# The tail of a two-layer decoder trunk, rewritten: norms on finished rows, an FFN in two passes, a convolution in four phases

### What does this kernel compute?

```python
def reference(x, c, ...):
    cs = jax.nn.silu(c)
    for i in range(2):
        mod = cs @ ada_w[i] + ada_b[i]
        sh1, sc1, g1, sh2, sc2, g2 = split(mod, 6)
        h = rms_norm(x, norm_mix_g[i]) * (1 + sc1) + sh1
        mix = hybrid_mixer(h, ...) if i == 0 else conformer_conv(h, ...)
        x = x + g1 * mix
        h = rms_norm(x, norm_ffn_g[i]) * (1 + sc2) + sh2
        x = x + g2 * swiglu(h, ffn_w_gate[i], ffn_w_up[i], ffn_w_down[i])
    return rms_norm(x, final_norm_g)

def conformer_conv(h, w1, b1, w_dw, b_dw, ln_g, ln_b, w2, b2):
    a, gt = split(h @ w1 + b1, 2)
    u = causal_depthwise_conv(a * sigmoid(gt), w_dw, b_dw)   # 31 taps
    return silu(layer_norm(u, ln_g, ln_b)) @ w2 + b2

def swiglu(h, wg, wu, wd):
    return (silu(h @ wg) * (h @ wu)) @ wd
```

### What does the change do?

- Each stage now norms, shifts and transposes the rows that it has just finished, and leaves them in one buffer on chip (`hTn`) for the next stage. The inverse root is a power on GpSimd. There are 16 tiles of 128 rows and a halo of 32 rows where there were 17 tiles of 128.
- An FFN is one stage in two passes. The first computes gate and up for all 2816 features, one block of 128 features after the other over all rows, with weights loaded by block into a ring of four. The second is the down product. The hidden values stay on chip.
- The modulation of layer 1 is computed inside the first pass of layer 0's FFN: VectorE weighs 128x256 blocks of the weights, and one product with ones sums the partitions of each.
- The convolution handles rows by phase modulo 4. Products with 0/1 matrices sort the rows into phases; 9 products of 128x128 by 128 columns for each 32 channels and 128 groups of rows do the 31 taps. The result is row-major and stays on chip.
- The layer norm uses VectorE's statistics instructions on rows, and fp32 transposes bring the normed rows back to feature-major. In the output projection the loads go out in another order, and the transposes for the next tile come behind the products of a tile.

```diff
+def _phase_taps(w):
+
+    out = np.zeros((4, 32, 32, 9, 4), np.float32)
+    for q in range(4):
+        for j in range(9):
+            for p in range(4):
+                tap = 30 - 4 * j + q - p
+                if 0 <= tap <= 30:
+                    out[q, :, :, j, p] = w[tap].reshape(32, 32).T
+    return out.reshape(128, 32 * 36)
...
+            def pool_rstd(self, pool, i, n):
+                ss = self.ss[i % 2]
+                pool.wait_ge(*self.sq.at(i + 1))
+                pool.tensor_scalar(ss[0:n, 1:2], ss[0:n, 0:1], 1.0 / D, EPS, ALU.mult, ALU.add).then_inc(*self.var.up())
+                pool.wait_ge(*self.var.at(i + 1))
+                pool.tensor_tensor(ss[0:n, 2:3], ss[0:n, 1:2], mhalf[0:n], ALU.pow).then_inc(*self.rstd.up())
+
+            def dve_scale(self, dve, i, x, n):
+                dve.wait_ge(*self.rstd.at(i + 1))
...
+            NT = len(tiles)
+            NC_ = tiles[-1][0] + tiles[-1][1]
+            pieces = ([(0, HALO)] if l == 0 else []) + [(NC_ - 2048 + i * 512, 512) for i in range(4)]
+            NP = len(pieces)
+            RW = 4
+            with ExitStack() as es:
+                hid = sb(es, "hid", [128, 22, NC_], BF16)
+                Wd = sb(es, "Wd", [128, 22, D], BF16)
+                pgu = pss(es, 6, "pgu")
+                esn = ExitStack()
+                wd_ld = sems.pool_dma()
+                w_ld = sems.pool_dma(RW)
+                gate_mm, up_mm, silu, hid_done = sems.eng(4)
+                wgl, wul, wdl = wv(w_gate[l]), wv(w_up[l]), wv(w_down[l])
+
+                with ExitStack() as esa:
+                    Wgu = sbs(esa, RW, "Wgu", [128, 2, 8, 128], BF16)
+                    sgl = sbs(esa, 3, "sgl", [128, 512])
+                    if modulate:
+                        mw = sb(esa, "mw", [128, 8, 256])
+                        macc = sbs(esa, 3, "macc", [128, 256])
+                        mrow = sb(esa, "mrow", [1, 256])
+                        mvec = sb(esa, "mvec", [1, 2, 256])
+                        p_mod = ps(esa, "p_mod")
+                        mw_ld, mv_ld, mr_st = sems.dma(), sems.dma(), sems.dma()
+                        macc_d, msum_mm, mrow_d = sems.eng(3)
+                    NS = 22 * 4
+                    units = [[divmod(x, 8) for x in range(192 * s // NS, 192 * (s + 1) // NS)] if modulate else [] for s in range(NS)]
...
+                        for ft in range(22):
+                            if ft >= RW:
+                                pool.wait_ge(*up_mm.at((ft - RW + 1) * NP))
+                            cols = slice(ft * 128, (ft + 1) * 128)
+                            pool.dma_start(out=Wgu[ft % RW][:, 0], in_=wgl[:, :, cols]).then_inc(*w_ld[ft % RW].up())
+                            pool.dma_start(out=Wgu[ft % RW][:, 1], in_=wul[:, :, cols]).then_inc(*w_ld[ft % RW].up())
+                            if 4 <= ft < 15:
+                                k = 2 * (ft - 4)
+                                pool.dma_start(out=Wd[:, k:k + 2, :], in_=wdl[:, k:k + 2, :]).then_inc(*wd_ld.up())
...
+                        for ft in range(22):
+                            pe.wait_ge(*w_ld[ft % RW].at(2 * (ft // RW) + 2))
+                            for pi, (c0, n) in enumerate(pieces):
+                                a = ft * NP + pi
+                                if a >= 3:
+                                    pe.wait_ge(*silu.at(a - 2))
+                                for k in range(8):
+                                    m = pe.matmul(pgu[2 * (a % 3)][:, 0:n], Wgu[ft % RW][:, 0, k, :], hT[:, k, c0:c0 + n], start=(k == 0), stop=(k == 7))
+                                m.then_inc(*gate_mm.up())
+                                if a >= 3:
+                                    pe.wait_ge(*hid_done.at(a - 2))
+                                for k in range(8):
+                                    m = pe.matmul(pgu[2 * (a % 3) + 1][:, 0:n], Wgu[ft % RW][:, 1, k, :], hT[:, k, c0:c0 + n], start=(k == 0), stop=(k == 7))
+                                m.then_inc(*up_mm.up())
...
+                        def weigh(b, k):
+                            if k == 0:
+                                dve.wait_ge(*mw_ld.at(b + 1))
+                                if b >= 3:
+                                    dve.wait_ge(*msum_mm.at(b - 2))
+                                dve.tensor_scalar(macc[b % 3], mw[:, 0, :], cs[:, 0:1], 0.0, ALU.mult, ALU.add).then_inc(*macc_d.up())
+                            else:
+                                dve.wait_ge(*macc_d.at(8 * b + k))
+                                dve.scalar_tensor_tensor(macc[b % 3], mw[:, k, :], cs[:, k:k + 1], macc[b % 3], ALU.mult, ALU.add).then_inc(*macc_d.up())
...
+                            for b in range(24):
+                                cols = slice(b * 256, (b + 1) * 256)
+                                if b >= 1:
+                                    sp.wait_ge(*macc_d.at(8 * b))
+                                sp.dma_start(out=mw, in_=awl[:, :, cols]).then_inc(*mw_ld.up())
...
+                        pe.wait_ge(*wd_ld.at(11))
+                        pe.wait_ge(*hid_done.at(A))
+                        for t in range(NT):
+                            c0, n = tiles[t]
+                            for c2 in range(2):
+                                r = 2 * t + c2
+                                if r >= 4:
+                                    pe.wait_ge(*gated.at(r - 3))
+                                for ft in range(22):
+                                    m = pe.matmul(pgu[r % 4][0:n], hid[:, ft, c0:c0 + n], Wd[:, ft, c2 * 512:(c2 + 1) * 512], start=(ft == 0), stop=(ft == 21))
+                                m.then_inc(*down_mm.up())
+                            if not final and t >= 1:
+                                nm.pe_turn(pe, t - 1, tiles[t - 1][1])
+                        if not final:
+                            nm.pe_turn(pe, NT - 1, tiles[NT - 1][1])
...
+                        def product(ct):
+                            for pi, (c0, n) in enumerate(pieces):
+                                a = ct * 5 + pi
+                                if ct % 4 == 0 and pi == 0:
+                                    pe.wait_ge(*w_ld[ct // 4].at(1))
+                                    pe.wait_ge(*w_ld[2 + ct // 4].at(1))
+                                if a >= 2:
+                                    pe.wait_ge(*u_done.at(a - 1))
...
+                        def select(ct):
+                            pe.wait_ge(*u_done.at(5 * ct + 5))
+                            for s in range(5):
+                                r = 5 * ct + s
+                                if r >= 2:
+                                    pe.wait_ge(*sel_out.at(r - 1))
+                                for cg in (range(4) if s == 0 else (s - 1,)):
+                                    for q in range(4):
+                                        lhs = sel[:, cg, 96 - 32 * q:224 - 32 * q]
+                                        if s == 0:
+                                            m = pe.matmul(pse[r % 2][:, cg * 8:(cg + 1) * 8], lhs, u[ct % 2][:, q:HALO:4], start=(q == 0), stop=(q == 3))
+                                        else:
+                                            m = pe.matmul(pse[r % 2], lhs, u[ct % 2][:, HALO + q:TC:4], start=(q == 0), stop=(q == 3))
+                                m.then_inc(*sel_mm.up())
+
+                        def convolve(ct):
+                            pe.wait_ge(*dg_done.at(4 * ct + 4))
+                            pe.wait_ge(*sel_out.at(5 * ct + 5))
+                            for g4 in range(4):
+                                r = 4 * ct + g4
+                                if r >= 2:
+                                    pe.wait_ge(*v_done.at(r - 1))
+                                for cg in range(4):
+                                    for j in range(9):
+                                        x0 = 8 + 128 * g4 - j
+                                        m = pe.matmul(pcv[r % 2][:, cg * 128:(cg + 1) * 128], X[ct % 2][:, cg, x0:x0 + 128], Dg[:, cg, j, :], start=(j == 0), stop=(j == 8))
+                                m.then_inc(*cv_mm.up())
+
+                        pe.wait_ge(*s_ld.at(1))
+                        product(0)
+                        select(0)
+                        for ct in range(8):
+                            if ct + 1 < 8:
+                                product(ct + 1)
+                            convolve(ct)
+                            if ct + 1 < 8:
+                                select(ct + 1)
...
+                        def taps(ct):
+                            for cg in range(4):
+                                if ct >= 1:
+                                    dve.wait_ge(*cv_mm.at(4 * ct))
+                                g = ct * 4 + cg
+                                dve.tensor_tensor(Dg[:, cg].rearrange("p j (h c) -> p (j h) c", h=4), BL(wdw[:, g * 36:(g + 1) * 36], 2, [128, 36, 32]),
```

(102 more changed lines are left out.)

1013 lines of the change are left out of this document (528 added, 485 removed).

### Where does the old version spend its time?

The page is one execution under the profiler, slowest core; times in us unless marked ns, Lnnn a source line. Parts: engine busy times, 40 slices in busy tenths (PEclk is TensorE's granted clock), DMA queues, the critical chain, the costliest instruction groups (busy, mean ns, idle before and its releaser), DMA issues.

```text
span 5703.8 us, 61177 instructions; the slowest of 8 cores (5651.1 to 5703.8 us)
## 1 busy us (share of the span) xinstructions
PE 3698.8 (65%) x19070; PEld 1757.8 (31%) x19070; DVE 2190.8 (38%) x2916; ACT 1499.1 (26%) x2612; POOL 834.4 (15%) x565
## 2 busy tenths in 40 slices
PE   6287776998245445334556565575974996647588
PEld 2143442443122212222323232233432442213233
DVE  0306777122677877245646331121212001512122
ACT  0534554112222222133433001211103432221112
POOL 0500000000033333100000112221203001421211
PEclk8598887999565665655555777788986998768799
DMA  6532322442211121465442556115254002351241
GB/s 209 148 130 52 63 60 78 111 105 90 74 58 53 53 65 44 117 174 155 128 142 78 169 165 142 45 56 126 95 175 137 21 30 70 120 126 67 73 115 62
DMA packets 443927, 567.95 MB, mean 100 GB/s; under 512 B 197792, under 2 KB 316512, under 8 KB 432352
## 3 DMA queue, kind: packets, MB, share of 16 engines
q1 hardware_dynamic: 372592, 453.31, 24.9%
q0 software_dynamic: 58544, 85.56, 8.6%
q10 hardware_dynamic: 12480, 25.17, 1.3%
HBM read 443.23 MB, written 188.97 MB: 111 GB/s over the span
## 4 chain that ended last, share of the span: by engine, by line
PE 50%; DVE 15%; DMA 12%; issue 11%; ACT 7%; POOL 3%; SPq 1%; DVEq 1%; POOLq 0%; ACTq 0%; another core or an unknown queue 0%
PE pf2a_u L1125 6%; PE pff_u L559 5%; PE pff_u L563 5%; PE pff_u L575 5%; DMA OA<-ost_u 4%; PE pfc_u L747 4%; PE pf_u L2004 4%; PE modps_u L295 3%; PE pf2d_u L1279 3%; DVE Mt_u L1607 2%; PE pf2b_u L1033 2%; PE pf2d_u L1298 2%; PE pf2d_u L1289 2%; DMA Wu_u<-ffn_w_up 1%; ACT xc_u L1168 1%
## 5 line engine op out<-in xcount | busy, mean ns | idle before, releaser
L559 PE MATMUL pff_u<-hTf_u,Wg_u 128*128 128x512 bf16 (+1 forms) x1584 | 355.0, 368 | 111.0 <-DMA Wu_u<-ffn_w_up 96.7
L1863 PE MATMUL p_o_u<-VAg_u,Pbl_u 128*128 128x65 bf16 (+2 forms) x1952 | 195.6, 235 | 286.9 <-DVE ost_u L1909 192.1
L1885 ACT ACTIVATE Ptl_u<-p_s_u 128x512 f32<-128x512 f32 (+2 forms) x552 | 266.0, 483 | 397.2 <-PE p_s_u L1845 279.0
L1125 PE MATMUL pf2a_u<-hT_u,Wc_u 128*128 128x512 bf16 x1536 | 355.2, 395 | 17.3 <-DMA Wc_u<-hy_w_in 17.1
L632 DVE TENSOR_TENSOR hid_u<-sgl_u,pff_u 128x512 bf16<-128x512 f32 (+1 forms) x198 | 127.0, 643 | 594.9 <-PE pff_u L563 469.9
L563 PE MATMUL pff_u<-hTf_u,Wu_u 128*128 128x512 bf16 (+1 forms) x1584 | 350.5, 365 | 0.0
L1191 DVE SCALAR_TENSOR_TENSOR acc_u<-raw_u,cw_u,acc_u 128x2048 f32<-128x2048 f32 x144 | 338.6, 2351 | 15.0
L575 PE MATMUL pff_u<-Wd_u,hid_u 128*128 128x512 bf16 x1452 | 329.1, 389 | 10.8 <-DVE hid_u L632 10.8
L1899 DVE TENSOR_TENSOR Pbl_u<-Ptl_u,Ep_u 128x512 bf16<-128x512 f32 (+2 forms) x552 | 296.6, 537 | 71.2 <-ACT Ptl_u L1885 69.3
L1485 PE MATMUL p_seg_u<-Dm_u,ustr_s_u 128*128 128x512 f32 x272 | 230.9, 958 | 93.1 <-ACT Lt_u L1549 78.5
L1656 POOL TENSOR_TENSOR Dm_u<-tri_s_u,dtAall_u 128x512 f32<-128x512 f32 x136 | 198.2, 1463 | 622.2 <-PE p_seg_u L1485 617.2
(11 more groups left out here) (214 smaller groups left out, 5570.6 us busy)
## 6 DMA issues: line engine op xcount, KB each, us to landing
oa_u<-OA SPq DMA_DIRECT2D x102, 260.0 KB, 6.7
OA<-ost_u SPq DMA_DIRECT2D x392, 65.0 KB, 2.1
xt_u<-xe SPq DMA_DIRECT2D x49, 512.0 KB, 7.9
adaw_u<-ada_w ACTq DMA_DIRECT2D x12, 2048.0 KB, 10.2
adaw_u<-ada_w SPq DMA_DIRECT2D x12, 2048.0 KB, 10.5
Kp_u<-Kd SPq DMA_DIRECT2D x24, 1024.0 KB, 6.2
XSB<-stg_u SPq DMA_DIRECT2D x80, 256.0 KB, 4.0
xsb_u<-XSB SPq DMA_DIRECT2D x32, 640.0 KB, 5.5
```

The costliest lines, as they stand in the source:

```text
L559: m = pe.matmul(pg[:, 0:N], Wg[:, k, ft * 128:(ft + 1) * 128], hT_[:, k, 0:N], start=(k == 0), stop=(k == 7))
L1125: m = pe.matmul(pf[r % 5], Wc[cbk % 2][:, k, ci * 128:(ci + 1) * 128], hT[:, k, tt * 512:(tt + 1) * 512], start=(k == 0), stop=(k == 7))
L1863: m = pe.matmul(p_o[idx % 2][0:n, hh * 65:(hh + 1) * 65], Pbl[idx % 3][:, c0:c0 + n], VAg[:, kbc - b, head * 66:head * 66 + 65], start=(b ...
L1885: act.activation(quarter(Ptl[idx % 3], nbk, n, 2), quarter(p_s[idx % 3], nbk, n, 4), AF.Exp, scale=0.125).then_inc(*exp_d.up())
```

### What were the times without the change?

| what | value |
|---|---|
| time, median of 2 runs | 5722.45 us (5690.24 to 5754.65) |
| profiled execution | 5705.37 us, its span 5703.8 us |
| mean granted TensorE clock, both dies | 0.763 |
| PE / DVE / ACT / POOL busy | 65% / 38% / 26% / 15% |
| chain that ended last | PE 50%, DVE 15%, DMA 12%, issue 11%, ACT 7% |

### What was predicted before the run?

From 3490.1 us on, TensorE was taken to set the time, though badly fed. The terms sum to 768 us saved; 5722 less 768 is 4954, say 4960 us, between 4850 and 5150 us.

### Did it help?

The edit saved 13.5% of the run time.

The changed kernel took 5001.19 us, median of 11 runs (4929.25 to 5212.74); the kernel before, timed beside it, 5781.95 us. In some executions the cores of one die or of both show a lower granted clock and take longer; the ratio of the executions without that is 0.8648, 95% interval 0.8579 to 0.8717: faster by 13.5%. The profiled execution has a span of 4935.8 us against 5703.8 us, 768.0 us less.

A forecast was written before the change was run, and what follows sets the result against it.

The forecast's parts named there:

- FFN of layer 0 with modulation and norm: Layer 0's FFN stage: 911 us falls to 550, 361 saved, including 35 us lost to the modulation's single weight buffer.
- FFN of layer 1: Layer 1's FFN stage: 697 us falls to 302 + 151 + 32 = 485 us, 212 saved.
- First product and convolution: Convolution stage: 359 us falls to 290, 69 saved; product 120, selection 30, 1152 small products 104, loading 36 us.
- Layer norm and second product: Stage behind the convolution: 246 us falls to 150 us, 96 saved.
- Output projection: Output projection stage: 30 us saved by norms and loads that overlap.
- Weights in rows of 512 bytes: FFN weight loads: at 134 ns a packet, 17.2 us a block against 13.7 us of products, adding about 150 us, giving 5110.
- The clock: Tail: starved passes keep TensorE at clock 0.50, roughly 1470 us double, kernel about 6400 us; slower given 0.01.

### Why was the prediction right, and where single terms missed?

**Main cause.** The kernel became faster because the FFNs and what stood between them stopped leaving TensorE idle: of the 768.0 us that the profiled execution lost (5703.8 to 4935.8 us), 578 us lie in the two FFNs, the modulation of layer 1 and the norm behind it. Before, TensorE waited 285.7 us for the norm's shifted rows between the FFN's groups of rows and 96.7 us for its weights. After, the gate products waited 21.7 us for weights and the up products 22.2 us for VectorE. Taking only the norms out of the groups of the kernel before shortened the first halves by 224 us, but the two stages that they then needed, and weights that had been hidden, left 56 us of it (ratio 0.9887, interval 0.9813 to 0.996). Putting only the three norms of the changed kernel back into stages of their own cost 126 us, putting only the modulation back 91 us; 13 and 15 us of these lie ahead of the output projection, where nothing differs. The two passes with streamed weights are worth about 205 us beyond that, 502.8 + 473.9 us against 593.8 + 587.5 us with two halves and the norm outside. Reckoned from these runs, the 578 us are 228 us for the norms taken out of the halves, 145 us for the modulation and the norm behind it, and 205 us for the passes; the norms that now ride in other stages cost 33 and 82 us there. No single part carries the result.

**The total.** The forecast was 4954 us from 5722 us, a ratio of 0.866; measured was 0.8648. The terms summed to 768 us, and the spans differ by 768.0 us. That agreement is partly luck: two terms missed by about 70 us each in opposite directions.

**FFN of layer 0 with modulation and norm, 361 us forecast.** 355 us came. The rate forecast for a product of 512 columns, 0.2146 us, nearly held. The 35 us put down for the modulation's single buffer were too few: with the modulation in its own stage the FFN took 502.8 us instead of 556.8, so hiding it costs 54 us, 47 of them in the first pass. The mechanism was right as far as it was seen: VectorE stood 149.9 us ahead of loads of modulation weights, and each of TensorE's ten waits for VectorE, 22.2 us in all, ended within 2 us after such a load. What the term left out are the 48 products that sum the partitions, 14.9 us of TensorE's time and 2.8 us of waiting. Without the modulation the two passes took 502.8 us where the other terms gave 515, and that covered most of the difference.

**FFN of layer 1, 212 us forecast.** 223.5 us came. The passes took 312.5 and 161.4 us, nearly their products alone.

**First product and convolution, 69 us forecast.** 58 us came, out of wrong sizes that nearly cancel, which is luck. The 1152 small products took 65.6 us, 0.057 us each, not 104 us. The forecast had 0.126 us for a small product at half clock and then took 0.09 us, although half of 0.126 is 0.063 and gives 73 us. The sorting into phases took 60.5 us, not 30, and the first pointwise product about 128 us, not 120. TensorE waited 56.6 us at the start for the selection matrices, not 36, because their load stands behind 8 MB of weights in the same queue and the first product waits for them, which it would not have to:

```profile
PE pfc_u L882 <- DMA sel_u<-sel: 56.6, 1, 56.6
```

**Layer norm and second product, 96 us forecast.** Only 24 us came: 246.0 to 221.6 us, not to 150. This is the step that failed. The forecast has no working for its 150 us and does not name the chain add, square, root, scale, shift, which is closed by GpSimd's own order at 8.7 to 8.95 us a tile. The 16 tiles take 142 us in it, and 77 us go to what stands before them: statistics, transposes and activations of each block of four tiles. With the norm in its own stage this stage took 139.4 us and the norm stage 79.8 us, so here the norm was moved and nothing of it hidden. The products of a tile, 3.4 us, are too short for it. Turning the order on VectorE changed nothing, and turning GpSimd's too gave 5.5 us; neither opened the loop, so what an open loop would give is not shown.

**Output projection, 30 us forecast.** 97 us came. The term was mis-sized because it counted overlap of norms and loads and left out the transposes. Before, TensorE did the next tile's transposes ahead of a tile's products and so waited 121.8 us for VectorE's attention rows; behind the products the wait is 43.7 us. For the loads of these rows VectorE had waited only 15.2 us, so there was little to win from their order. With the transposes alone put back ahead, the stage took 452.4 us, 196 us more, since the norm then rides in the same loop. Without the norm the stage took 222.9 us.

**Weights in rows of 512 bytes.** The forecast feared that these narrow rows of weights cost 134 ns a packet, and 150 us in all. The software queue's packets, most of them these rows, took 70 ns each on average, so by my reckoning a block's 2048 packets fill 16 engines for about 9 us, under the 13.7 us of its products, and without the modulation the first pass waited for weights only at its start, 12.6 us.

**The clock.** The feared case, in which starved passes keep TensorE at its lower level, did not come: 0.96 to 0.99 were granted in the passes. The lower level did show where the norm stands alone: two norm stages of the kernel with the norms apart show 0.50, the lower level of 1.2 GHz, with TensorE busy 17.2 of 82.7 us. The layer norm's stage has 0.71.

### What carries over to other kernels?

Put a norm behind work that is longer a tile than its chain through the engines: here, with a chain of about 8.7 us, 16 us were paid behind 9.4 us of down products a tile and 82 us behind 3.4 us of pointwise products. Add up the chain, including each engine's own order and every single buffer, before calling a stage bound by its busiest engine. When a wait is removed, look what it had been hiding: the kernel before lost 183.2 us to weights instead of 96.7 once its norm was out of the way.

### What did the runs show of the hardware that was not expected?

- A product whose moving side is read with a step of four bf16 values took about twice as long. The 121 recorded selection products of 512 columns were busy 56.1 us, 0.46 us each and 631 ns from start to end, against 0.2146 us for dense columns at full clock. The clock is not the reason: from 4044.0 to 4050.6 us the granted clock was 1.00, and 15 of them took 6.96 us, again 0.46 us each, while the dense products just behind them took 1.89 us for 8. What part the step has and what the 0/1 matrices have was not separated.
- VectorE's scale with two inputs on chip and GpSimd's add delay each other: started 0.13 us after an add, the scale took 2.21 us for 1.28, and the pair of adds 3.48 us for 2.50. The Trainium skill, page "SBUF — State Buffer", section "SBUF: two separate sides", says that such operations arbitrate for one shared pair of ports that is held for the full instruction, with the other side blocked; both lengthenings, 0.93 and 0.98 us, are near what was left of the other's instruction, about 1.1 us each by the recorded starts, so this trace agrees.
- 128 x 128 by 128-column products with a new stationary matrix each ran at 0.057 us apiece. A quarter of the 512-column rate of 0.2146 us is 0.054 us, so loading a new matrix for each cost little.
